# A hybrid decoder layer on eight cores: the late weight stream in transfers of two units, and the last eviction's first sum ahead of the copy

## The diff under test

Two edits. `LOAD_UNITS` goes from 1 to 2, but `loads_of` now joins a unit to the one before it only if it lies behind the unit `late`, the first of the output projection; before that each unit stays a load of its own. From there on two neighbouring units of a tile are one transfer of 1 MB with 8 KB in each partition. And in `done_down` VectorE makes its first sum when the tile's last unit is used, and waits for ScalarE's copy only ahead of the second.

```diff
-LOAD_UNITS = 1
+LOAD_UNITS = 2
...
-def loads_of(units):
+def loads_of(units, late):
...
-        if v and len(out[-1]) < LOAD_UNITS and v["tile"] is u["tile"] and v["chunk"] + v["m"] == u["chunk"] and n > sum(EARLY) and not u["alone"]:
+        if v and len(out[-1]) < LOAD_UNITS and v["tile"] is u["tile"] and v["chunk"] + v["m"] == u["chunk"] and n > late and not u["alone"]:
...
-    def finish(self, first, units):
+    def finish(self, first, units, late):
...
-        self.loads = loads_of(units)
+        self.loads = loads_of(units, late.pos)
...
-    sc.finish(first, phase0 + phase1 + phase2 + heads_late(yn) + [u for t in wo for u in t.units] + ff + [u for t in down for u in t.units])
+    sc.finish(first, phase0 + phase1 + phase2 + heads_late(yn) + [u for t in wo for u in t.units] + ff + [u for t in down for u in t.units],
+              late=wo[0].units[0])
...
                 elif k == "done_down":
                     hh = h[:, s["n"] * N:(s["n"] + 1) * N]
+                    dve.wait_ge(sem["used"], s.past(s["tile"].last, "used"))
+                    nc.vector.tensor_tensor(hh, ps[s["tile"].banks[0]][TOP, :], hh, ALU.add)
+                    fence()
                     dve.wait_ge(sem["comb"], s.past(s, "comb"))
-                    nc.vector.tensor_tensor(hh, ps[s["tile"].banks[0]][TOP, :], hh, ALU.add)
-                    fence()
                     nc.vector.tensor_tensor(hh, hh, tmp[TOP, s["tmp"], :], ALU.add).then_inc(sem["free_dve"], 1)
```

More of the change, by code:

```diff
@@ L1371, in _ @@
                     hh = h[:, s["n"] * N:(s["n"] + 1) * N]
-                    dve.wait_ge(sem["comb"], s.past(s, "comb"))
+                    dve.wait_ge(sem["used"], s.past(s["tile"].last, "used"))
                     nc.vector.tensor_tensor(hh, ps[s["tile"].banks[0]][TOP, :], hh, ALU.add)
                     fence()
+                    dve.wait_ge(sem["comb"], s.past(s, "comb"))
                     nc.vector.tensor_tensor(hh, hh, tmp[TOP, s["tmp"], :], ALU.add).then_inc(sem["free_dve"], 1)
```

## What the kernel has to compute

```python
xn = rmsnorm(x, attn_norm_g)
proj = xn @ w_in                       # latents, queries, keys, values, gates
# MLA: 16 heads; q = rmsnorm(cq) @ w_uq, k and v = rmsnorm(ckv) @ w_uk, w_uv; causal attention
y_mla = o_mla @ w_proj_mla
# NSA: 16 heads in 4 groups; compressed, selected and window attention, summed by gates
y_nsa = o_nsa @ w_proj_nsa
gm = sigmoid(g_merge)                  # two gates per channel
h = x + (gm[:, :, 0] * y_mla + gm[:, :, 1] * y_nsa) @ w_out
hn = rmsnorm(h, ffn_norm_g)
ff = (silu(hn @ w_ffn_gate) * (hn @ w_ffn_up)) @ w_ffn_down
return h + ff
```

## Baseline

| | before |
|---|---|
| median of 3 runs | 1020.77 us |
| the profiled execution | 1017.15 us |
| its span, slowest core (5) | 1015.3 us |
| spans of the 8 cores | 1007.2 to 1015.3 us |
| TensorE matmuls busy | 865.8 us, 85% |
| VectorE, ScalarE, GpSimd busy | 289.4, 251.4, 115.0 us |
| read from memory | 313.11 MB, mean 309 GB/s |
| loads of 512 KB from w_half | 251, and two of 256 KB |

### Profiler output for the unedited kernel

One profiled execution on the slowest core, in us unless ns is written; L12 is line 12 of the kernel. 1 busy time (PEld: TensorE's weight loads), 2 busy tenths in 40 slices (PEclk: granted clock), 3 DMA queues, 4 the chain that ended last, 5 costly groups with the idle time before them and its releaser, 6 DMA issues.

```text
span 1015.3 us, 11001 instructions; the slowest of 8 cores (1007.2 to 1015.3 us)
## 1 busy us (share of the span) xinstructions
PE 865.8 (85%) x4110; PEld 415.6 (41%) x4110; DVE 289.4 (29%) x556; ACT 251.4 (25%) x559; POOL 115.0 (11%) x207
## 2 busy tenths in 40 slices
PE   5759999999999989999999999976767666667676
PEld 3436667766766545566534444311111111111111
DVE  5515344342423224555434322211111111111000
ACT  4223333343333334343323321110000000000000
POOL 6710002230100233222200000000000000000000
PEclk9779999999999999999999999999999999999999
DMA  9599999899999999968999999999999999999997
GB/s 268 164 277 308 302 270 321 280 327 325 327 328 295 293 315 328 318 228 294 288 337 314 338 323 334 323 336 325 326 334 331 331 330 327 334 322 337 321 343 253
DMA packets 91664, 314.12 MB, mean 309 GB/s; under 512 B 10335, under 2 KB 10591, under 8 KB 91547
## 3 DMA queue, kind: packets, MB, share of 16 engines
q1 hardware_dynamic: 91531, 312.89, 94.6%
q10 hardware_dynamic: 80, 0.52, 0.2%
HBM read 313.11 MB, written 0.26 MB: 309 GB/s over the span
## 4 chain that ended last, share of the span: by engine, by line
PE 54%; DMA 39%; POOLq 2%; POOL 1%; issue 1%; DVE 1%; SPq 1%; ACT 1%; DVEq 0%
PE ps L1552 23%; DMA more_raw<-w_half 19%; DMA whi_raw<-w_half 8%; PE ps L1542 7%; DMA raw<-w_half 7%; PE ps L1543 7%; PE ps L1544 7%; DMA raw<-w_shared 5%; PE ps L1658 4%; PE ps L1524 3%; POOLq L1382 2%; PE ps L1693 2%; POOL x_sq L1413 1%; POOL x_sq L1410 0%; SPq L841 0%
## 5 line engine op out<-in xcount | busy, mean ns | idle before, releaser
L1552 PE MATMUL ps<-more_raw,hS 128*64 128x512 f32 x432 | 117.1, 620 | 49.8 <-DMA more_raw<-w_half 49.1
L1542 PE MATMUL ps<-whi,xT_hi 128*128 128x384 f32 (+2 forms) x320 | 124.0, 387 | 7.6 <-DVE wlo L1096 6.7
L1544 PE MATMUL ps<-whi,xT_lo 128*128 128x384 f32 (+2 forms) x320 | 119.0, 372 | 0.0
L1096 DVE TENSOR_TENSOR wlo<-raw,whi 128x1024 fp32r<-128x1024 f32 (+2 forms) x68 | 77.0, 1137 | 109.6 <-ACT whi L858 109.5
L858 ACT ACTIVATE tmp<-ps 64x512 f32<-64x512 f32 (+2 forms) x71 | 33.3, 469 | 287.6 <-PE ps L1552 286.9
L858 ACT ACTIVATE whi<-raw 128x1024 fp32r<-128x1024 f32 (+2 forms) x68 | 64.7, 954 | 110.1 <-DMA raw<-w_shared 106.1
L1543 PE MATMUL ps<-wlo,xT_hi 128*128 128x384 f32 (+2 forms) x232 | 86.8, 374 | 0.0
L1552 PE MATMUL ps<-raw,xS 128*64 128x384 f32 (+2 forms) x328 | 72.1, 556 | 13.6 <-DVE xT_lo L1112 13.6
L1542 PEld LDWEIGHTS ps<-whi,xT_hi 128*128 128x128 f32 x320 | 62.0, 194 | 45.1 <-issue 22.3
L1552 PEld LDWEIGHTS ps<-more_raw,hS 128*64 128x64 f32 x432 | 22.2, 135 | 140.7 <-DMA more_raw<-w_half 118.3
L1544 PEld LDWEIGHTS ps<-whi,xT_lo 128*128 128x128 f32 x320 | 62.0, 194 | 6.8
(11 more groups left out here) (254 smaller groups left out, 1092.1 us busy)
## 6 DMA issues: line engine op xcount, KB each, us to landing
more_raw<-w_half SPq DMA_DIRECT2D x152, 512.0 KB, 19.2
raw<-w_shared SPq DMA_DIRECT2D x112, 512.0 KB, 9.3
more_raw<-w_shared SPq DMA_DIRECT2D x109, 512.0 KB, 10.0
raw<-w_shared SPq DMA_DIRECT2D x80, 384.0 KB, 10.0
raw<-w_half SPq DMA_DIRECT2D x54, 512.0 KB, 18.7
whi_raw<-w_half SPq DMA_DIRECT2D x45, 512.0 KB, 18.9
more_raw<-w_shared SPq DMA_DIRECT2D x32, 384.0 KB, 9.5
whi_raw<-w_shared SPq DMA_DIRECT2D x15, 512.0 KB, 13.4
```

The costliest lines, as they stand in the source:

```text
L1096: nc.vector.tensor_tensor(raw_of(u, wlo), raw_of(u, raw), hi_of(u).bitcast(F32), ALU.subtract).then_inc(sem["lo"], 1)
L1542: nc.tensor.matmul(dst, x_hi, w_hi, start=first and not (shared and t), stop=False, skip_group_check=shared)
L1544: ins = nc.tensor.matmul(dst, x_lo, w_hi, start=False, stop=last, skip_group_check=shared)
L1552: ins = nc.tensor.matmul(dst, x, w_hi, start=c0 + c < 2, stop=c0 + c >= tile.chunks - 2, skip_group_check=True)
```

## A guess before measuring

The prediction took the rate of the w_half weight stream to bound the kernel from 657 us on. Stream -6.1, later issue 0, tail +0.3 and eviction -0.6 made -6.4 us, from 1020.8 to 1014.4 us, range 1004 to 1026 us.

## Measured

New time over old: 0.9906, so faster.

The changed kernel's time is 0.9906 of the kernel before, 95% interval 0.9882 to 0.9929: 9.6 us faster, 7 to 12. The undisturbed runs lie at 1010.4 and 1010.8 us against 1018.9 to 1021.4 before; the plain median of all four, 1040.5, says nothing here, since in two of them one or both dies ran disturbed at a lower granted clock (0.87 to 0.91), and the ratio leaves those out. Forecast were 1014.4 us and 6.4 us saved. The profiled execution took 1010.79 us with a span of 1009.0 (cores 997.3 to 1009.0).

What follows compares the result with a forecast made beforehand.

Steps and rivals of the forecast that it cites:

- The stream is the bound from 657 us on, and what it wins arrives at the end: From 657 us matmuls wait for w_half landings, DMA share 1.00; whatever the stream wins from 600 us on arrives at the end.
- Packets of 8 KB: From the output projection on, an 8 KB row travels as one packet: 137 packets per MB instead of 275.
- 5.4 ns a packet, 6.1 us: half of 10.8 ns: Saving on the 132.1 MB stream from the output projection on, half by choice; likeliest case, 1014.4 us, chance 0.37.
- The row behind it: The 200 to 300 us stretch, 305.0 packets and 48.82 engine-us per MB, against 700 to 1000 us: 10.8 ns a packet.
- The bound on the wrong side: Worst end for the stream, from 300 to 400 us: 1.2 us per MB the wrong way, 9.9 us lost.
- The neighbour's part: In the late stream, some 8.4 of 48.5 us per MB is waiting brought on by the pair's other core; saved time may return there.
- Later issue: From 590 to 606 us pairs wait for room for both units: cost 0, or 4 us if the cover were gone.
- TensorE's backlog at the end: After the last pair lands TensorE has four units' worth to do, 3.9 against 3.6 us: 0.3 us taken as cost.
- The eviction: At the kernel's end the first sum starts with ScalarE's copy: 0.6 us saved, between nothing and 0.76 us.
- The full price: Rival for the late stream: packets' own cost comes back in full, 10.8 ns each, 12.2 us, 1008.3 us; chance 0.19.
- The memory as the only limit: Rival for the late stream: the pair's memory limits, not the sixteen engines; 1020.5 us, chance 0.22 shared with no wider packets.
- served worse with 8 KB: Rival for the late stream: memory serving two neighbours handles 8 KB packets worse than 4 KB; 9.9 us lost, 1030.4 us, chance 0.22.

Runs made afterwards that it cites:

- the one with rows of 16 KB and a fine end: Four units to a transfer from the output projection on, but pairs for the very last down projection tile, against the changed kernel; ratio to before 0.9947.
- the last version: Four units to a transfer in the gate and up tiles alone, pairs elsewhere, against the changed kernel; ratio to before 0.9879.

## Looking back

### Why the prediction was right, and where its size was off

- *The stream is the bound from 657 us on, and what it wins arrives at the end.* Right: the share stayed at 1.00 and the time fell by what 132 MB gained.
- *Packets of 8 KB.* Right: the 1490 packets under 8 KB are all small ones, 137.3 in all per MB.
- *5.4 ns a packet, 6.1 us: half of 10.8 ns, the rest going back into waiting for the neighbour.* The mechanism was right, the size too small, and this is the term that was off. On one chip, eight cores each, the price fell by 9.6 ns a packet, 10.9 us; by the rates and by the ratio of the transfers alone it is 9.8 us. (The slowest cores of before and after give 7.7 ns and 8.8 us, those of the two kernels on one chip 7.1 ns and 8.0 us.) The halving was the step that failed.
- *The row behind it.* That the unhalved 10.8 ns comes near is partly luck. It is core 5's alone: with the same two stretches of the kernel before, the other cores give 5 to 44 ns (core 4: 48.70 less 48.56 us per MB over 27 packets; core 6: 49.63 less 48.30 over 31). The bound on the wrong side was core 5's too: from 300 to 400 us its price of 49.69 is the highest of the eight, and core 4 has 48.45, no more than later.
- *The neighbour's part.* The halving rested on the idea that engine time saved turns into waiting at the shared memory. With 9.6 ns of gain beside a neighbour, little of it can have done so. How much can't be read from the windows in which one core of a pair has nearly or quite finished and the other still streams. They are 5 us long: the kernel before (cores 5 and 2), the one with rows of 2 KB (core 6), the changed one (core 7) and the one with rows of 16 KB and a fine end (core 5):

```profile
1001.00:1006.00 5.00, 3.62 (x14) 0.79 (x16) 0.00 (x0) 0.00 (x0) 0.00 (x0) 1.00 1.02 397
...
1001.00:1006.00 5.00, 4.24 (x16) 0.79 (x16) 0.00 (x0) 0.00 (x0) 0.00 (x0) 1.00 0.99 400
```

```profile
1016.00:1021.00 5.00, 4.08 (x16) 0.79 (x16) 0.00 (x0) 0.00 (x0) 0.00 (x0) 1.00 1.05 385
```

```profile
989.00:994.00 5.00, 3.33 (x18) 0.71 (x16) 0.00 (x0) 0.00 (x0) 0.00 (x0) 1.00 1.01 414
```

```profile
992.00:997.00 5.00, 3.90 (x20) 1.00 (x18) 0.00 (x0) 0.00 (x0) 0.00 (x0) 1.00 1.00 418
```

  Share x 16 over the rate gives 41.1 and 39.6 engine-us per MB for the one layout of 4 KB, and 43.6, 39.0 and 38.3 for 2, 8 and 16 KB. Each lies 7 to 9 below what the same core paid beside its neighbour, so the waiting is there; but two cores of one kernel differ by as much as 4 KB and 8 KB rows do, and no share of the gain that goes back can be taken from this. No kernel was run that kept the neighbour still, so that the waiting's cause is argued from these windows alone.
- *Later issue: nothing.* Right, share 1.01 from 600 to 620 us. The kernels with four units and with pairs everywhere showed what lies behind that nothing: 5.6 us, and up to 9 us, once the cover was gone. Landing went from 19 to 34 us: neither the 19 of a queue that holds bytes nor quite the 38 of one that holds transfers.
- *TensorE's backlog at the end, 0.3 us.* It came to nothing: from the start of the last pair to the last matmul's end are 3.7 us in the changed kernel (1001.12 to 1004.78). Before, it is 3.65 us from the second unit of that pair, the row below, to 1010.55.

```profile
1006.90 1.08 PE L1552 MATMUL ps<-whi_raw,fS 128*64 128x512 f32 x4 [0.20 <-DMA whi_raw<-w_half]
```

- *The eviction, 0.6 us.* Right in the trace, 2.06 to 1.44 us; not resolved by the clock.
- *The rivals.* The full price, 12.5 us with the other terms, lies just outside the measured 7 to 12 us and the half, 6.4, just outside on the other side: the truth was between the two. From the 1020.8 us of the prediction the measured ratio gives 1011.2 us, at the edge of the 1011 to 1018 that it gave its likeliest case. The memory as the only limit (no gain) is refuted by the ratio up to rows of 8 KB, and served worse with 8 KB is refuted by 337 GB/s. The 567 ns of the residual's 8 KB packets were misleading for the w_half stream: there an 8 KB packet takes 0.997 x 290 x 16 us over the 11906 that aren't small, 389 ns, under the 397 from which the rival would have decided.
- *The Trainium skill, DMA: Bandwidth & Descriptors, Why small descriptors are slow.* Its fixed cost per packet made 4.6 us an estimate for this stage; the runs have the direction of it and about twice the size, 9.8 us for the transfers alone, and there the measurement decides. Its limit of some 358 GB/s for one of two streaming cores (HBM Reference, Specifications) was not touched: 346 GB/s, on core 7 of the last version from 700 to 900 us, was the most.

The sum now: 9.8 us from the stream, by the rates of eight cores on one chip, and 0.6 from the eviction make 10.4, beside the 9.6 us measured (7 to 12).

### What to carry to other kernels

Where the DMA share is at 1.00, a megabyte's price in engine time is what to compare, and it falls with longer rows, whatever the size of the transfer: lay the data out so that each partition's part of a transfer is one long row. Here that paid up to 8 KB, and a third as much per packet beyond. Then look for the place where the queue is thinnest and for the end: a wider transfer waits for more room and hands over more work at once, and both losses stayed hidden with two units and showed with four. When two stretches of a trace differ in the thing to be priced, read them on all eight cores before you take their difference, since one core's can be far from the others', and halve it only with a row that shows the half.

### What the runs showed of the hardware

- Longer rows make a megabyte cheaper for a queue that is full beside a streaming neighbour. On one chip, the mean of eight cores: 51.2, 48.2 and 46.9 engine-us per MB with rows of 2, 4 and 8 KB (316, 332 and 340 GB/s), 9 to 12 ns for each packet fewer. From 8 to 16 KB it is 47.0 to 46.8 on a second chip and 46.6 to 46.4 on a third, 2 to 4 ns.
- The price of one layout, rows of 8 KB, was 46.6 to 47.4 by chip (mean of eight cores), and the cores of one kernel differ by up to 0.5 with rows of 4 to 16 KB, by 1.3 with 2 KB.
- The queue doesn't hold a fixed number of bytes: from issue to landing were 14.0 us (4.4 MB at 317 GB/s) with rows of 2 KB, 19 us (6.4 MB) with 4 KB, 23.0 us (7.7 MB) with 4 KB in transfers of 1 MB, 34.0 us (11.5 MB) with 8 KB, and 26.9 us (9.2 MB) with 16 KB in transfers of 2 MB. What bounds it was not looked for.
- ScalarE and VectorE read two halves of one PSUM bank in the same moment, each as fast as alone (0.59 and 0.68 us).
- TensorE's granted clock over 700 to 900 us was 0.98 to 1.00 on the eight cores with pairs and 0.78 to 0.93 with fours on the gate and up tiles, when it waited longer in one piece between matmuls; seen on two chips.
